# Turning sixteen input tiles by DMA transposes instead of TensorE and VectorE in a decoder block on eight cores

**Trace summary.** The page is one execution under the profiler, slowest core; times in us unless marked ns, Lnnn a source line. Parts: engine busy times, 40 slices in busy tenths (PEclk is TensorE's granted clock), DMA queues, the critical chain, the costliest instruction groups (busy, mean ns, idle before and its releaser), DMA issues.

```text
span 1032.4 us, 16524 instructions; the slowest of 8 cores (1024.1 to 1032.4 us)
## 1 busy us (share of the span) xinstructions
PE 964.0 (93%) x5498; PEld 510.7 (49%) x5498; DVE 596.4 (58%) x826; ACT 354.0 (34%) x623; POOL 57.8 (6%) x65
## 2 busy tenths in 40 slices
PE   1767899999998899999999999999999999999997
PEld 1334687657785544444444434444444444444443
DVE  3456515568676644444456735748384757566487
ACT  4355427854575622222222422030303021211343
POOL 2040020010100100000000100000000000000000
PEclk9989999999998899999999999999999999999999
DMA  9555533150421496012067770040505050500034
GB/s 229 160 143 163 103 62 43 23 78 5 58 32 22 60 254 75 1 21 38 4 152 168 111 121 1 8 75 1 82 1 82 1 83 1 82 1 1 13 152 163
DMA packets 64016, 74.13 MB, mean 72 GB/s; under 512 B 19904, under 2 KB 48704, under 8 KB 63936
## 3 DMA queue, kind: packets, MB, share of 16 engines
q0 software_dynamic: 36704, 32.18, 22.3%
q1 hardware_dynamic: 27232, 40.90, 13.3%
HBM read 92.67 MB, written 8.39 MB: 98 GB/s over the span
## 4 chain that ended last, share of the span: by engine, by line
PE 85%; DMA 5%; DVE 4%; ACT 3%; issue 3%; DVEq 0%; ACTq 0%; SPq 0%; POOLq 0%
PE psf L399 62%; PE psf L443 8%; PE psf L447 6%; PE psf L454 3%; DMA arena<-arena 2%; DMA arena<-w_in 2%; ACT arena L718 1%; PE psf L477 1%; DVE arena L861 1%; PE psf L525 1%; DMA arena<-xh 1%; PE psf L468 1%; PE psf L519 1%; PE psf L557 1%; DVE arena L931 1%
## 5 line engine op out<-in xcount | busy, mean ns | idle before, releaser
L399 PE MATMUL psf<-arena 128*128 128x512 bf16 x3072 | 665.1, 380 | 2.2 <-DMA arena<-arena 2.2
L399 PEld LDWEIGHTS psf<-arena 128*128 128x128 bf16 x3072 | 300.8, 98 | 366.1 <-issue 5.3
L990 DVE SCALAR_TENSOR_TENSOR arena<-psf,arena 128x512 f32<-128x512 f32 x224 | 166.8, 750 | 30.7 <-PE psf L399 12.3
L820 ACT ACTIVATE arena<-psf 128x512 f32<-128x512 f32 x128 | 76.4, 597 | 312.4 <-PE psf L399 312.4
L978 DVE SCALAR_TENSOR_TENSOR arena<-psf,arena 128x512 bf16<-128x512 f32 x128 | 88.5, 692 | 138.7 <-ACT arena L820 138.6
L443 PE MATMUL psf<-arena 128*128 128x512 bf16 (+1 forms) x480 | 119.0, 389 | 16.5 <-DVE arena L868 9.7
L948 DVE TENSOR_TENSOR arena<-psf,arena 128x512 f32<-128x512 f32 x64 | 44.3, 692 | 97.2 <-PE psf L399 97.2
L782 ACT ACTIVATE arena<-arena 128x512 bf16<-128x512 f32 (+1 forms) x98 | 60.2, 620 | 64.3 <-DVE arena L911 35.3
L805 ACT ACTIVATE arena<-psf 128x512 f32<-128x512 f32 x64 | 38.1, 597 | 123.5 <-PE psf L399 123.5
L443 PEld LDWEIGHTS psf<-arena 128*128 128x128 bf16 x480 | 46.1, 101 | 63.0 <-issue 24.5
L447 PE MATMUL psf<-arena 128*128 128x256 bf16 x552 | 65.9, 273 | 0.0
(11 more groups left out here) (69 smaller groups left out, 506.4 us busy)
## 6 DMA issues: line engine op xcount, KB each, us to landing
arena<-xh SPq DMA_DIRECT2D x48, 512.0 KB, 8.3
arena<-w_m POOLq DMA_DIRECT2D x16, 1024.0 KB, 14.8
arena<-w_in POOLq DMA_DIRECT2D x20, 512.0 KB, 8.2
y<-arena SPq DMA_DIRECT2D x16, 512.0 KB, 2.7
arena<-w_out POOLq DMA_DIRECT2D x1, 2048.0 KB, 24.9
arena<-btab SPq DMA_DIRECT2D x3, 512.0 KB, 3.8
arena<-w_po POOLq DMA_DIRECT2D x4, 384.0 KB, 7.2
arena<-gmix_b SPq DMA_DIRECT2D x1, 512.0 KB, 6.9
```

Source lines behind the costliest of these rows:

```text
L399: inst = pe.matmul(o, lhsT=l, rhs=r, start=i == 0, stop=i == len(pairs) - 1)
L820: act.activation(out=rtmp[no % 2], in_=w512(ps), func=AF.Relu).then_inc(relu_done, 1)
L990: dve.scalar_tensor_tensor(out=hbuf[s][:, hs], in0=w512(full(dve, key)), scalar=r2[:, s:s + 1], in1=hbuf[s][:, hs], op0=ALU.mult, op1=ALU. ...
```

**Old kernel.**

| | before |
|---|---|
| median of 3 | 1032.92 us (1031.91 to 1033.01) |
| profiled execution | 1034.1 us, span 1032.4 us (cores 1024.1 to 1032.4) |
| TensorE busy | 964.0 us, 93% of the span |
| VectorE busy | 596.4 us, 58% |
| ScalarE busy | 354.0 us, 34% |
| TensorE busy in 80 to 120 us (four stretches of 10 us) | 6.80, 8.10, 8.15, 7.24 |
| the same in 130 to 140 and 140 to 150 us | 10.00, 10.00 |
| share of the DMA engines in 80 to 120 us | 0.41, 0.71, 0.58, 0.73 |
| VectorE: norm of a tile, mean of 32 | 1334 ns |
| VectorE: move of a chain, mean of 53 | 677 ns |

**Computes.**

```python
u = _rmsnorm(h, norm_mix_g[l])
z = jnp.einsum('bsd,dn->bsn', u, w_in[l])
q, k, v, pz, ga, gp = jnp.split(z, offs, axis=-1)
a = _attention_branch(q, k, v).astype(dt)          # (window, dilation) = (128,1), (512,4), (2048,16)
p = _pool_branch(pz, w_pool_grp[l], pool_scale[l]).astype(dt)
merged = (jax.nn.sigmoid(ga) * jnp.einsum('bsc,cd->bsd', a, w_att_out[l])
          + jax.nn.sigmoid(gp) * jnp.einsum('bsc,cd->bsd', p, w_pool_out[l]))
h = h + jnp.einsum('bsd,de->bse', merged, w_out[l])
m = _rmsnorm(h, norm_mlp_g[l])
hid = jnp.square(jax.nn.relu(jnp.einsum('bsd,df->bsf', m, w_mlp_in[l])))
h = h + jnp.einsum('bsf,fd->bsd', hid, w_mlp_out[l])
return _rmsnorm(h, norm_final_g)
```

**Patch.** The turns of tiles 16 to 31 leave TensorE's order, and their copies leave VectorE's. SyncE issues for each one DMA transpose from the normed tile in SBUF straight into `uTh`, once the tile is normed; in SyncE's order it stands behind the load of the tile six further on. Who read `uTh` after VectorE's copy now waits for the transpose (`halo_turned`). The buffers for normed tiles go from four to eight.

```diff
@@ -18,7 +18,7 @@
-NXN = 4
+NXN = 8
@@ -98,7 +98,7 @@
             out.append(chain)
-            if T < 7:
+            if T < 3:
                 out.append(("tr", 4 * T + 4 + s))
@@ -291,7 +291,7 @@
-        xn = [V(168 + 2 * i, 2 * KB, BF16) for i in range(NXN)]
+        xn = [V(168 + 2 * i if i < 4 else 182 + 2 * (i - 4), 2 * KB, BF16) for i in range(NXN)]
@@ -351,6 +351,7 @@
+        ut_in = [sem("ut_in%d" % i) for i in range(NXN)]
@@ -398,6 +399,9 @@
+        def halo_turned(e, i):
+            e.wait_ge(ut_in[i % NXN], 16 * (i // NXN - 16 // NXN + 1))
@@ -484,10 +488,11 @@
                 if key[0] in ("k", "kh") and key[1:3] == (2, 0):
-                    T = key[3] + (4 if key[0] == "kh" else 0)
-                    emptied(pe, [("tr", 4 * T + s) for s in range(4)])
-                elif key == ("v", 2, 0, 2):
-                    emptied(pe, [("tr", i) for i in range(16, 32)])
+                    if key[0] == "k":
+                        emptied(pe, [("tr", 4 * key[3] + s) for s in range(4)])
+                    else:
+                        for i in range(16 + 4 * key[3], 20 + 4 * key[3]):
+                            halo_turned(pe, i)
@@ -855,17 +860,18 @@
             def normed(i):
                 dve.wait_ge(rstd_done, i // 2 + 1)
-                if i >= NXN:
+                if i >= 16 + NXN:
+                    halo_turned(dve, i - NXN)
+                elif i >= NXN:
                     full(dve, ("tr", i - NXN))
@@ -878,7 +884,8 @@
-                    turned_out(4 * T + s)
+                    if T < 4:
+                        turned_out(4 * T + s)
                     if s < 2:
                         normed(4 * T + s + 2)
@@ -1064,7 +1071,7 @@
-            emptied(pool, [("tr", 31)])
+            halo_turned(pool, 31)
             pool.tensor_copy(out=uThl, in_=uTh[:, :, 1920:2048]).then_inc(uthl_done, 1)
@@ -1123,8 +1130,14 @@
-            for i in range(8, 32):
-                load_x(i)
+            for i in range(8, 38):
+                if i < 32:
+                    load_x(i)
+                if i >= 16 + NX:
+                    n = i - NX
+                    sp.wait_ge(xn_done, n + 1)
+                    sp.dma_start(out=uTh[:, :, (n - 16) * 128:(n - 15) * 128], in_=xn[n % NXN], transpose=True
+                                 ).then_inc(ut_in[n % NXN], 16)
```

More of the change, by code:

```diff
@@ L864, in turned_out @@
             def turned_out(i):
-                dst = uT[:, 0:8, i * 128:(i + 1) * 128] if i < 16 else uTh[:, 0:8, (i - 16) * 128:(i - 15) * 128]
                 key = ("tr", i)
                 ps = full(dve, key)
-                dve.tensor_copy(out=dst, in_=ps[:, :].bitcast(BF16)[:, 0:1024].rearrange("p (c t) -> p c t", c=8)
+                dve.tensor_copy(out=uT[:, 0:8, i * 128:(i + 1) * 128], in_=ps[:, :].bitcast(BF16)[:, 0:1024].rearrange("p (c t) -> p c t", c=8)
                                 ).then_inc(ps_done[at[key][0]], 1)
```

**Estimate beforehand.** The prediction took a loop of waits, not a full engine, to bound the input stage: 3 x 0.8 (loop) + 2 x 1.4 (loads) + 4 x 1.5 (clock) = 11 us, trimmed to 8, giving 1041 us, range 1034.5 to 1048.

**Effect.** Slower: a run takes 1.5% more time than it did.

| | before | after |
|---|---|---|
| undisturbed timed runs | 1029.19 to 1033.01 us (4) | 1046.66 and 1047.97 us |
| ratio, 95% interval | 1 | 1.0148 [1.0126, 1.0170], slower |
| spans of the eight cores in the profiled execution | 1024.1 to 1032.4 us | 1037.4 to 1045.0 us |
| TensorE / VectorE busy | 964.0 / 596.4 us | 955.2 / 586.8 us |
| TensorE idle ahead of the lines of the k, q and kh chains | 16.5 us | 42.1 us, 29.3 of them on a DMA |

Two more runs of the changed kernel (1075.55 and 1088.51 us) had one die at a lower clock and are left out. TensorE and VectorE did become less busy, by 9 and 10 us, and the kernel takes 15 us more.

What follows compares the result with a forecast made beforehand.

Steps and rivals of the forecast that it cites:

- TensorE and VectorE were not the limit: Input stage, about 71 to 123 us: TensorE isn't full; part of the four turns and four copies removed per round lay in gaps.
- The loop and its length without contention: Rounds of four tiles: a loop of waits, 12.7 to 13 us long instead of 12.06, 0.6 to 0.9 more per round.
- The clock: Input stage rounds: gaps lower the granted clock, a chain takes 3.40 us instead of 1.89; 1.5 us in each of four rounds.
- The first round: Start of the older tiles' first chain: at about 86 us in either kernel, as the norms don't finish sooner.
- Contention with the loads: First two rounds: an x load of 4.2 us landing time queues ahead of each transpose; 1.4 us on each of two rounds.
- The weight loads: Input stage, after the first two rounds: weight loads compete with the transposes; given no size of their own.
- The way to the other side: Input stage: clock stays up, transposes land in under 3 us, round about 11 us, kernel about 1029 us; faster 0.1.

**Why the direction was right and the size short.**

The forecast was 1041 us, 8 us slower, in a range up to 1048; it came out 15 us slower (ratio 1.0148, interval 1.0126 to 1.0170). The main cause is the one forecast: the transposes were put on a loop. A group's last two tiles are squared only after ScalarE has moved out the first chain of the group before, and that chain waits for all four transposes of its own group. Squares, norm, issue, landing and chain therefore stand one behind the other in every round behind the first. The rounds of four tiles went from 14.1, 13.4, 12.0 and 12.1 us to 17.7, 17.9, 14.9 and 14.1 us (means over the cores), and TensorE waited 10.6, 8.7, 5.9 and 4.1 us for DMA on the slowest core. The same loop ran before the change, and there too the first chain waited for all four tiles of its group, which I had taken for new; but from the last norm of a group to its first chain it took 2.6 us there and 7.2 us here (slowest cores, second round here). With ScalarE's squares and VectorE's norms put ahead of the moves, the second round fell to 10.9 us and the kernel to 1.0051 of the one before, though the third round rose to 21.4 us; with two weight loads moved out of the transposes' way as well, the kernel came to 1.0007, inside the noise. The weight loads moved alone gave 1.0146, nothing. Not run were the same two edits in the kernel before: whether the new order would have made that one faster too, and the DMA transposes still cost something against it, is open.

Point by point:

- **TensorE and VectorE were not the limit: right.** They lost 9 and 10 us of busy time and the kernel gained none of it. In this stage both idled already.
- **The loop and its length without contention: right.** I had summed 12.7 to 13 us for a round with chains at full clock. The last round, free of loads, took 14.1 us with its chain at half clock, 1.7 us more than in that sum; without them it is 12.4.
- **The clock: mechanism right, size trimmed wrongly.** I had allowed 1.5 us in each of four rounds, 6 us, and then cut the whole sum from 11 to 8 because not every gap would drop the clock. Every gap of the four did, on every core: a chain of eight matmuls took up to 3.57 us, that is 2.4 GHz gone to 1.2, behind gaps of 4.1 us as behind those of 10.6; behind the third of them the value chain was slow too on seven of the eight cores (2.3 to 3.2 us instead of 1.9). The Trainium skill, page "TensorE: Matmul & The Clock Gate", section "Part 1: The HAM clock gate", says that "the default state is throttled, and activity releases the throttle"; the traces agree, the clock was back after each slow chain. With extra matmuls in the gaps the first, second and, on seven cores, the fourth of these chains were back at 1.89 us and the kernel took 1.0104 of the one before instead of 1.0148; in its profile the stage was 2.5 us shorter. So the clock is a part, not the main cause: in the run at 1.0007 two chains were still slow.
- **The first round: the term I left out.** I had the first older chain start at the same time in both kernels. Measured from the first chain of the last own group it starts 3.7 us later (17.7 us against 14.1). The norm of tile 19 ended at 79.6 us, its transpose was issued at 82.9 and landed at 88.2. SyncE needs 1.23 us and more to issue one transpose, against 0.33 for a load, and up to 2.6 where the DMA engines are full; four transposes and four loads in one order make a queue at SyncE itself. These 3.7 us are not on the loop: with squares and norms ahead of the moves the first round still took 17.9 us, and with the transposes issued ahead of the loads 17.2.
- **Contention with the loads: too small.** I had 1.4 us on two rounds. In the kernel before ten loads took 49.2% of 28 us of all engines, 1.4 us each, and nine transposes of the MLP's input 12.3% of 120 us, at most 1.6 us each. By this estimate a round of four loads and four transposes, as the first two are, holds 12 us of DMA, as much as a round before was long. Transposes landed after 5.5 us (median, 76 to 104 us) instead of 3.1. Issuing the transposes ahead of the loads gave 1.0099, though the profiled execution explains only 0.5 us of that gain; this term stays between 0.5 and 5 us.
- **The weight loads: hidden here, not absent.** With only eight tiles by DMA the kernel was no faster but took 1.0163: the last groups' transposes then came exactly beside two weight loads, landed after 7.9 us (median), one of them held SyncE for 5.66 us at its issue, and TensorE waited 16.7 us in one piece. In the full change the loop delays the transposes so far that the weights are through: they were issued at 104.5 us and took 12.1 us to land, and the last transpose of the third group was issued at 116.5. Whoever shortens the loop alone runs into them.
- **The way to the other side** (the clock stays up, transposes land in under 3 us, a round of 11 us, 1029 us) didn't come; both its conditions failed. A second round of 11 us did come once the order was changed, and even then the kernel was at best level.

That the delay stays to the end held: from the start of the stage of the gates on both kernels take 667.6 and 667.8 us. Between the input stage and there 1.7 us came back (means over the cores of the profiled executions). In the last 30 us or so ahead of the gates five of eight cores showed a granted clock of 0.77 in the kernel before, none in the changed one, and none to three in the others; why is open.

**What to carry to other kernels.**

Taking work off an engine that waits bought nothing here; what counted was the loop that sets the round, and that the replacement's latency (issue, queue, landing) stood on it. Before a DMA takes the place of a fast on-chip step, put it off the loop first, so that its consumer runs a group behind its producer, and add up what else the DMA engines carry in that stretch: four loads and four transposes came to some 12 us in each of the first two rounds, by the estimate above. Count the issuing engine's time as well. Gaps of 4 us and more on TensorE cost more than their length here, since the chain behind each ran at half clock. And an experiment with half the change can land on a worse collision than the whole; read its trace before reading its time.

**What the runs showed of the hardware that I had not expected.**

- A DMA transpose of 128x1024 bf16 holds SyncE for 1.23 us (minimum of 16) and up to 2.61 us beside full DMA engines; a load of 512 KB holds it 0.33 us. Beside the two weight loads it got worse: up to 5.66 us with eight tiles by DMA, up to 7.43 us with sixteen and squares and norms ahead (slowest cores).
- Loads issued by GpSimd and transposes issued by SyncE held each other up: with eight tiles by DMA two weight loads took 14.3 us to land, against 11.3 in the kernel before, and transposes 7.9 us, up to 10.9 us in the changed kernel itself, against 3.1 us for a transpose of the MLP's input. The Trainium skill, page "DMA: Bandwidth & Descriptors", section "Issuing engines are not separate DMA queues", says that DMAs started by ScalarE, SyncE or GpSimd run on the same sixteen DMA engines and interleave; the runs with squares and norms ahead agree (third wait 14.3 us in the mean of the cores with the weight loads beside it, 7.3 us with them moved away).
- The half clock came behind every gap of 4 to 11 us of the changed kernel, on all eight cores, while the gaps of 1.4 us in the steady rounds of the kernel before left it at full. Between them the length alone doesn't tell: with squares and norms ahead, gaps of 1.7 to 3.2 us left it at full on all cores, but behind a gap of 2.0 us in the run with extra matmuls one core's chain took 2.87 us.
